# Two changes to the order in which VectorE normalises: ahead of layer 0's gate products, and spread over the output groups between layers

## The diff under test

In layer 0 the second tile's `xn` are put into the list before the first gate product, and from then on the `xn` of the tile after the next stand behind a tile's two `glu`, sixteen entries at once, where they stood in two portions of eight, each behind a `glu` of chunk 0 or 1 and ahead of the norm that makes the next ones. A tile's `xn` thus stand one tile ahead of where they stood. Between layers, and in the last norm, each output group is followed by two products (`xn`, or `fin` in the last norm), and the `pf` that stand next, where it was followed by four entries of any kind. For tiles that have `pf` between the `xn` that is the same two products; for the third tile it was three, then four, and for the fourth and fifth four and four.

```diff
@@ order_of_work
+    def drip2():
+        n = 0
+        while drips and n < 2:
+            n += drips[0][0] != "pf"
+            drip(1)
+        while drips and drips[0][0] == "pf":
+            drip(1)
+
...
     for ti in range(2):
         for _ in norms(ti):
             pass
-        if ti == 0:
-            drip(2 * NCH)
+        drip(2 * NCH)
     for l in range(DEPTH):
         if l == 0:
             for ti in TI:
@@
                     w.append(("glu", 0, c, ti))
                     if c == 0:
                         w.append(("tin", 0, 0, ti))
-                    drip(NCH)
                     for _ in nx:
                         break
+                drip(2 * NCH)
             finish()
@@
                 w.append(("out", l, ti, j))
                 square(l + 1, ti, j)
                 settle(5 if ti and j in (3, 4) else 3)
-                drip(4)
+                drip2()
             if ti >= 2:
                 glus(ti - 2)
```

## What the kernel has to compute

```python
def mixer_layer(x, conv_a_past, conv_c_past, lw):
    xn = rms_norm(x, norm_g)
    h = jnp.einsum('bld,de->ble', xn, w_in)  # (B, L, D_IN)
    a_val, a_gate, z_a, u, v, z_b, gb, gc, hc, z_c, gates = jnp.split(...)
    a = a_val * jax.nn.sigmoid(a_gate)
    a_conv, new_a = causal_dwconv(a, conv_a_past, w_conv_a)         # 31 taps
    ...
    g = jax.nn.sigmoid(gates + b_gate)...
    m = g[..., 0, :] * p_a + g[..., 1, :] * p_b + g[..., 2, :] * p_c
    y = x + jnp.einsum('bld,de->ble', m, w_out)
    return y, new_a, new_c, vn
```

## The kernel as it stood

| | us |
|---|---|
| time, median of 3 (lowest, highest) | 4221.06 (4219.42, 4221.29) |
| the profiled execution: its own time | 4221.18 |
| the profiled execution: span of the slowest core | 4219.6 |
| TensorE busy | 4101.0 (97%) |
| VectorE busy | 2432.6 (58%) |
| ScalarE busy | 1535.8 (36%) |
| GpSimd busy | 582.1 (14%) |

### Its profile

How to read it: one execution, slowest core, us unless ns; L and a number is a source line. 1 busy time by engine, 2 the same in 40 slices (tenths; PEclk the granted TensorE clock), 3 DMA queues, 4 the chain that set the end, 5 groups by cost and what they waited for, 6 DMA issues and landing times.

```text
span 4219.6 us, 69598 instructions; the slowest of 8 cores (4216.0 to 4219.6 us)
## 1 busy us (share of the span) xinstructions
PE 4101.0 (97%) x24576; PEld 2210.3 (52%) x24576; DVE 2432.6 (58%) x4424; ACT 1535.8 (36%) x2623; POOL 582.1 (14%) x574
## 2 busy tenths in 40 slices
PE   6999999999999999999999999999999999999998
PEld 3555555455555555545555555554555555555454
DVE  4883554554688265454568726545457873644645
ACT  5653112522566212242256621233235652124223
POOL 1710000000270000000037000000004500000000
PEclk9999999999999999999999999999999999999999
DMA  9332332224734133232653432224265243321325
GB/s 162 56 67 31 41 47 40 46 41 94 154 51 76 21 41 47 41 52 36 136 115 47 77 36 28 44 41 66 41 160 87 40 68 41 41 40 28 51 41 157
DMA packets 255299, 266.65 MB, mean 63 GB/s; under 512 B 10864, under 2 KB 247536, under 8 KB 254192
## 3 DMA queue, kind: packets, MB, share of 16 engines
q0 software_dynamic: 197120, 164.64, 28.7%
q1 hardware_dynamic: 57840, 97.56, 8.4%
HBM read 389.04 MB, written 46.66 MB: 103 GB/s over the span
## 4 chain that ended last, share of the span: by engine, by line
PE 83%; DVE 9%; issue 4%; ACT 2%; DMA 1%; SPq 0%; DVEq 0%; ACTq 0%
PE bank L568 74%; PE bank L657 6%; DVE S L1040 2%; DVE tmpD L1029 2%; PE bank L602 1%; DVE xn L1118 1%; DVE mbuf L995 1%; DMA S<-x 1%; PE bank L615 1%; PE bank L715 1%; PE bank L690 1%; DVE tmpD L1001 1%; DVE tmpD L1033 0%; DVE tmpD L1190 0%; ACT tmpD L844 0%
## 5 line engine op out<-in xcount | busy, mean ns | idle before, releaser
L568 PE MATMUL bank<-xn,wring 128*128 128x424 bf16 (+2 forms) x15360 | 2837.3, 343 | 45.1 <-DVE ab L1169 16.8
L568 PEld LDWEIGHTS bank<-xn,wring 128*128 128x128 bf16 x15360 | 1465.2, 98 | 1328.4 <-issue 75.6
L568 PE MATMUL bank<-S,wring 128*128 128x424 bf16 (+1 forms) x3520 | 701.4, 342 | 8.2 <-ACT tmpA L860 7.7
L860 ACT ACTIVATE tmpA<-bank,colh 128x424 f32<-128x424 f32 (+1 forms) x480 | 292.4, 613 | 982.6 <-PE bank L568 782.2
L1309 POOL DMA_DIRECT2D wring<-w_in x152 | 135.6, 895 | 2912.5 <-PE bank L568 2420.3
L568 PEld LDWEIGHTS bank<-S,wring 128*128 128x128 bf16 x3520 | 343.8, 98 | 294.0 <-issue 11.3
L1059 DVE SCALAR_TENSOR_TENSOR tmpA<-tmpA,bank 128x424 f32<-128x424 f32 (+1 forms) x320 | 190.2, 594 | 488.3 <-PE bank L568 485.6
L1055 DVE SCALAR_TENSOR_TENSOR mbuf<-tmpA,bank 128x424 bf16<-128x424 f32 (+1 forms) x160 | 95.1, 594 | 309.5 <-PE bank L568 302.4
L568 PE MATMUL bank<-mbuf,wring 128*128 128x424 bf16 (+1 forms) x1280 | 247.4, 342 | 0.0
L657 PE MATMUL bank<-wring,xn 128*128 128x512 bf16 (+1 forms) x1088 | 244.7, 379 | 0.0
L1062 DVE TENSOR_TENSOR mbuf<-tmpA,mbuf 128x424 bf16<-128x424 f32 (+1 forms) x320 | 191.5, 599 | 34.4 <-DVE tmpA L1059 1.4
(11 more groups left out here) (113 smaller groups left out, 3375.0 us busy)
## 6 DMA issues: line engine op xcount, KB each, us to landing
wring<-w_in POOLq DMA_DIRECT2D x56, 1024.0 KB, 11.6
wring<-w_in POOLq DMA_DIRECT2D x96, 512.0 KB, 10.9
xsc<-S SPq DMA_DIRECT2D x72, 212.0 KB, 9.6
S<-xsc SPq DMA_DIRECT2D x72, 212.0 KB, 9.2
S<-x SPq DMA_DIRECT2D x48, 212.0 KB, 12.5
nao<-sca SPq DMA_DIRECT2D x4, 2176.0 KB, 18.3
BiasB<-toep POOLq DMA_DIRECT2D x16, 512.0 KB, 12.9
squared<-toep POOLq DMA_DIRECT2D x16, 512.0 KB, 5.8
```

The source lines that it names most:

```text
L568: ins = mm(b[:, 0:n], lhsT=W[:, k, col0:col0 + 128], rhs=rhs[k], start=(k == 0), stop=(k == NCH - 1))
L860: act(out=g[:, 0:n], in_=banks[s][:, 0:n], func=AF.Tanh, bias=colh[:, l % 2, j, br:br + 1], scale=0.5).then_inc(A["gate"].sem, A["gate"].t ...
```

## Expected

TensorE, busy 97% of the span, was taken as the bound. Start 5, boundaries 11 and final norm 1.5, less about 2 for later waits: 4221 - 15.5, about 4206 us, range 4198 to 4217.

## On the chip

About level: a run takes 0.44% less time than it did.

The changed kernel takes 4203.06 us (median of six runs, lowest 4201.80) beside 4221.17 us (lowest 4219.42) for the kernel before on the same chip; the ratio is 0.9956, 95% interval 0.9943 to 0.9969. The spans of the cores, 4216.0 to 4219.6 us before, are now 4196.2 to 4201.1 us.

A forecast was written before the change was run, and what follows sets the result against it.

The forecast's parts named there:

- That only waits of TensorE count, at the two places: Whole kernel: TensorE is busy 97% of the span, so only its standstill at the two touched places can be won.
- Three boundaries, 11 us: Between layers: residuals come 1.2 to 2 us sooner, leaving about 0.5 of 4.3 us square waits; three boundaries give 11 us.
- About 2 us that later waits take back: In the sum of the gains: about 2 us subtracted for what later waits take back.
- The start, 5 us: Start of layer 0: 3.2 us saved as fifth tile's groups follow without a gap, about 2 us from the clock.
- The earlier xn waits go into the wait for the last x tile: Start of layer 0: the 2.2 us of the two earlier xn waits go into the wait for the last x tile.
- The landing of the last x tile doesn't move: Start of layer 0: DMA engines are full from 20 to 80 us, so this landing was taken as unmoved.
- That the landing of the last x tile is what the fourth tile's groups wait for: Start of layer 0: the longest square wait, 4.9 us, ends at this landing; the fourth token tile's groups stand behind it.
- The final norm, 1.5 us: Final norm: it has 2.7 us of waits for squares, of which 1.5 may go.
- The way to the other side: Layer 0 start: earlier third and fourth weight blocks delay last x tile 15 us, boundary gain partly stays: 4230 us; slower 0.05.

## Afterwards

### Why the prediction was right, and which of its steps were off

The main cause of the measured 18 us (0.44%): TensorE, busy 97% of the span, stood still for VectorE's work that was queued in the wrong order, at the start of layer 0 and at each of the three boundaries between layers. The boundaries give 12 us, the start about 5 to 7, the final norm 0.7; 0.7 us come back as a wait elsewhere. The forecast was 4206 us, a gain of 15.5; that it came within 3 us is in part errors that cancel, one boundary term too small, one final term too large, and 2 us set aside for later waits of which under half came.

**That only waits of TensorE count, at the two places.** Right. VectorE's busy time didn't change (2432.6 and 2433.4 us); only its order did. Beside runs of the kernel before, with only the order at layer 0's start changed the lowest time fell by 6.8 us, with only two products behind each output group by 11.8 us, and the whole change by 17.6 us.

**Three boundaries, 11 us, with 0.5 of the 4.3 us of waits for squares left.** Right: 0.5 us are left, and a boundary is 4.0 us shorter on every core (72.4 to 68.4 us), 12 us in all. The mechanism: a residual stands on VectorE behind the xn queued ahead of it, 0.59 us each; its square and the ones product follow, and TensorE waits at the latter. With eight xn ahead of one residual instead of two the waits grew to 13.3 us and the boundary to 87.6 us.

**About 2 us that later waits take back.** Too large: 0.7 show, and not where the boundaries end, for the xn wait there stayed at 1.7 us. The stretch between the second and the third boundary went from 966.8 to 967.0 us over the cores to 967.4 to 967.7. In the layer between them TensorE waits twice for the convolution outputs that ScalarE makes, 0.9 to 1.2 us in sum, where it waited once, 0.4 to 0.5. This comes with the start: with only the start changed it is there on every core as well, with only the spacing changed on none (966.8 to 966.9 us). With only the fifth tile's xn moved it came in layers 0 and 1 instead. What brings it wasn't tried.

**The start, 5 us, of which 3.2 are the xn wait and 2 the clock.** Right in size and nearly in its parts; what bounds the stretch was not named. From the fourth tile's start to the request of the next weight block it takes 14.0 to 14.2 us, where it took 18.8 to 20.0: 5.2 us on average over the cores. The fifth tile's groups began 10.8 to 11.9 us after the fourth's and now begin 7.7 us after them, 3.3 us on average. The other 1.9 come behind that, where the clock no longer falls a second time (granted clock on the traced slowest cores from 70 to 80 us: 0.84 before, 1.00 after). The prediction has the fifth tile's groups follow the fourth's without a gap. In the traced execution they do, but two lengths happen to meet there: the fourth tile's groups, partly at the low clock, take as long as the norm with its 1.28 us of table load, 1.2 of Ln and Exp and 4.6 of xn. With the third and fourth weight blocks held back the fourth tile ran at the full clock in 5.89 us, TensorE then waited 1.81 us for the xn, and the fifth tile began 7.71 us after the fourth as well. What limits the stretch now is the norm. One reading was off without harm: ahead of the fifth tile's xn VectorE had one gate product and a transpose of the fourth tile to do behind the reciprocal root, at 70.65 and 71.35 us, and not two gate products.

The Trainium skill, "ScalarE: Activation LUTs", section "What ACT_TABLE_LOAD costs", gives about 1283 ns for a table load and adds about 1380 ns of drain for every switch. The trace agrees on the load, 1.28 us. It shows no drain at the first boundary, where the load starts at 1067.49 us, 0.02 us after ScalarE's last square, and Ln right behind the load at 1068.78; the measurement decides. The Trainium skill, "ScalarE: Activation LUTs", section "Table sets: the hidden batching unit", puts Ln and Exp in one set. The trace agrees: one load ahead of Ln and none between it and Exp.

**The earlier xn waits go into the wait for the last x tile.** Not decided to the last microsecond. The prediction counted the 2.2 us of the second and third tile's xn waits as nothing. The total of waits for squares did rise as that of xn waits fell (16.1 to 18.0, 5.4 to 0), and with only the fifth tile's xn moved ahead the 14.0 us were there in full; but that kernel's ratio is 0.9986 (0.9968 to 1.0004), against 0.9974 (0.9959 to 0.9989) with the whole start changed. Its layers 0, 1 and 3 were about 1 us longer each and its layer 2 up to 0.8 shorter, so the difference arose behind the start.

**The landing of the last x tile doesn't move, since the DMA engines are full.** The fact held: it was asked for at 40 to 42 us over the cores where it had been at 44 to 46, and landed at 59.8 to 64.4 us (median 61.4) where it had landed at 60.8 to 63.6 (62.0). The reason wasn't shown. With the fourth weight block held back until the landing it landed at 58.6 to 62.9 us (60.7), with the third block as well at 58.0 to 59.5 (58.8), but with nothing held back and only the start changed at 54.8 to 63.5 (59.1). So four megabytes of other reads account for 3 us at most, perhaps for nothing, of a load of 0.2 MB that takes 13 to 23 us over all kernels and cores. The step that isn't borne out is that these blocks, asked for at the same time, set the landing by filling the engines. With both held back the DMA share from 50 to 60 us was 0.56 to 0.64 over the cores, where it is 1.04 to 1.10 in the changed kernel; on the slowest core it fell to 0.33 from 56 to 58 us, and the x tile landed at 58.6. Still under way then were the second block (to 52 us), the x tiles themselves and two reads of convolution states, 1.1 and 0.2 MB, asked for at 27 to 30 us; these landed at 53 to 58 and 58 to 64 us in all kernels. Which of them it is wasn't tried. The Trainium skill, "DMA: Bandwidth & Descriptors", section "Queues, rings and completion order", says that each DMA engine takes turns between its queues packet by packet. By that the x tiles, which SyncE asks for, share with whatever GpSimd has asked for as long as that queue holds anything, and it held the states until 58.8 us with both blocks away; no run here shows the turns themselves.

**That the landing of the last x tile is what the fourth tile's groups wait for.** True on most cores, where the groups begin some 1.0 us behind it. But with only the start changed it landed on one core at 54.8 us, and the groups began at 59.5, behind the squares and ones products of the fifth tile's norm. With both weight blocks held back three cores began 1.9 to 2.7 us behind the landing. An earlier landing alone would soon stop paying.

**The final norm, 1.5 us.** The term that was too large: from first to last product it is 0.7 us shorter (52.3 to 51.6 us), and the waits for squares fell only from 2.7 to 2.3 us. The traces show why. The first four tiles had 1.1 us of these waits, since the first two tiles' products stood in pairs already, and 0.3 are left. In the last tile, behind whose output groups TensorE has only the ones products left, the waits grew from 1.5 us (1.04 and three of 0.16) to 2.0 (0.52, 1.30, 0.16).

**The way to the other side (weight blocks asked for earlier delay the last x tile by 15 us).** Didn't come: the third block was asked for at 32 us as before and the fourth at 46 where it had been at 44, because they are released by x tiles whose own landing hardly moved.

### What to carry to other kernels

Where one engine is the bound and a second feeds it through a third, look at what is queued ahead of the feeding operation, not at how busy its engine is: four 0.6 us products ahead of a residual on a 58% busy engine cost the bound engine 0.8 to 1.4 us each time, eight of them up to 3.7. Put work that nobody waits for yet in portions no longer than the slack to the next consumer. Before hoping for an earlier arrival from an earlier request, find what the transfer is waiting on, and what would hold its consumer next.

### What the runs showed of the hardware

Repeated short waits of TensorE cost more than they last. With four waits of up to 3.7 us a boundary, the waits for squares grew by 12.8 us and the boundary by 19.2. The granted clock over it was 0.83 to 0.91 in stretches of 20 us, where it is 1.00 in the changed kernel, whose waits of up to 1.7 us in the same place don't show in the clock.

The last x tile, 208 KB, asked for at 40 to 46 us, with a DMA share of 1.07 to 1.17 from 40 to 50 us, landed at 57 to 64 us in every kernel, on one core at 54.8. With 4 MB of other reads withheld the landings lay within 1.5 us of each other (58.0 to 59.5), beside 2.6 to 8.7 us in the other kernels, and none came before 58 us.
